# The last additions of expert rows moved from VectorE into the gathering DMA

### Which function is being tuned?

```python
def rmsnorm(x, g):
    xf = x.astype(jnp.float32)
    xf = xf * lax.rsqrt(jnp.mean(xf * xf, axis=-1, keepdims=True) + EPS)
    return xf.astype(x.dtype) * g
...
    y_buf = lax.map(run, (x_buf.reshape(n_blocks, MOE_BLOCK, D), blk_expert)).reshape(P, D)
    out = jnp.zeros((N, D), h.dtype).at[t_buf].add(y_buf * w_buf[:, None].astype(h.dtype))
...
        x = x + gt2[:, None, :] * hier_moe(h, w_router_group[l], w_router_expert[l], w_up[l], w_gate[l], w_down[l])
    return rmsnorm(x, g_norm_final)
```

### Which lines change?

Both gathers of a tile get `compute_op=ALU.add` and write to the residual rows `WF["x"][t]` in place of buffers of their own; the first waits for the load of these rows, the second for the first. VectorE's sixteen additions go, and ScalarE's square waits for the second gather itself. GpSimd takes root `t - 4` right behind the issue of second gather `t`, and the last four after the loop. VectorE finishes tile `t - 1` right behind the mean of tile `t`.

```diff
@@ -750,14 +750,16 @@
 
             steps(pool, lambda: rounds, step)
 
-            def rows_of(e, name, t):
+            def add_rows(e, t):
                 nc.gpsimd.indirect_dma_start(
-                    out=WF[name][t], out_offset=None, in_=y_dram,
-                    in_offset=bass.IndirectOffsetOnAxis(ap=srow[:, e, t:t + 1], axis=0)).then_inc(G(f"f_y{t}"), 16)
+                    out=WF["x"][t], out_offset=None, in_=y_dram,
+                    in_offset=bass.IndirectOffsetOnAxis(ap=srow[:, e, t:t + 1], axis=0),
+                    compute_op=ALU.add).then_inc(G(f"f_y{t}"), 16)
 
             pool.wait_ge(G("m_end"), 1)
             for t in range(T):
-                rows_of(0, "y1", t)
+                pool.wait_ge(G(f"ld_x{t}"), 32)
+                add_rows(0, t)
             pool.wait_ge(G("m_end"), 2)
 
             def f_root(t):
@@ -766,8 +768,10 @@
 
             for t in range(T):
                 pool.wait_ge(G(f"f_y{t}"), 16)
-                rows_of(1, "y2", t)
-            for t in range(T):
+                add_rows(1, t)
+                if t >= LAG:
+                    f_root(t - LAG)
+            for t in range(T - LAG, T):
                 f_root(t)
 
 
@@ -1052,7 +1056,7 @@
             own(A(small[:, 62:63], expo[:, 0:1], ACT.Copy), G("m_end"))
 
             for t in range(T):
-                act.wait_ge(G("f_sum"), t + 1)
+                act.wait_ge(G(f"f_y{t}"), 32)
                 own(A(WF["sq"], WF["x"][t], ACT.Square, accum_out=f_sq[t]), G("norm_sq"))
 
 
@@ -1658,13 +1662,7 @@
             low_hidden(count(rounds) - 1)
             down_rows(count(rounds) - 1, 1, place(count(rounds), TAIL, DOWN[1])[0])
 
-            for t in range(T):
-                dve.wait_ge(G(f"ld_x{t}"), 32)
-                dve.wait_ge(G(f"f_y{t}"), 16)
-                own.go(V.tensor_tensor(WF["x"][t], WF["x"][t], WF["y1"][t], ALU.add))
-            dve.wait_ge(G("m_end"), 2)
             dve.wait_ge(G("ld_gf"), 16)
-            own.wait()
             def f_finish(t):
 
                 xf = WF["x"][t]
@@ -1677,16 +1675,10 @@
                 own(V.tensor_scalar(f_ms[t], f_sq[t], 1.0 / D, EPS, ALU.mult, ALU.add), G("norm_ms"))
 
             for t in range(T):
-                xf = WF["x"][t]
-                dve.wait_ge(G(f"f_y{t}"), 32)
-                own(V.tensor_tensor(xf, xf, WF["y2"][t], ALU.add), G("f_sum"))
+                f_mean(t)
                 if t >= 1:
-                    f_mean(t - 1)
-                if t >= LAG:
-                    f_finish(t - LAG)
-            f_mean(T - 1)
-            for t in range(T - LAG, T):
-                f_finish(t)
+                    f_finish(t - 1)
+            f_finish(T - 1)
 
 
         @block.tensor
```

### What does the profiler show before the change?

The page is one execution under the profiler, slowest core; times in us unless marked ns, Lnnn a source line. Parts: engine busy times, 40 slices in busy tenths (PEclk is TensorE's granted clock), DMA queues, the critical chain, the costliest instruction groups (busy, mean ns, idle before and its releaser), DMA issues.

```text
span 1594.8 us, 21442 instructions
## 1 busy us (share of the span) xinstructions
PE 1424.1 (89%) x7372; PEld 1111.2 (70%) x7372; DVE 1096.2 (69%) x1471; ACT 906.3 (57%) x1220; POOL 271.8 (17%) x192
## 2 busy tenths in 40 slices
PE   4999999999999897788899956999999999999980
PEld 2785537888878785466666745888888888888860
DVE  2726996632467873533344465999999999999967
ACT  5514767879974103333445315777777777777732
POOL 0000102410010102100000002223322332223115
PEclk9999999999999897799999967999999999999995
DMA  9213544555524236111111137999999999999986
GB/s 361 85 53 115 176 132 169 189 211 211 178 80 143 64 125 222 53 60 67 53 53 47 40 125 265 388 398 402 404 404 396 396 394 400 400 396 396 393 330 257
DMA packets 99076, 360.14 MB, mean 226 GB/s; under 512 B 11448, under 2 KB 23992, under 8 KB 74304
## 3 DMA queue, kind: packets, MB, share of 16 engines
q1 hardware_dynamic: 74816, 292.13, 48.2%
q0 software_dynamic: 11264, 33.57, 6.1%
q10 hardware_dynamic: 12928, 33.56, 5.4%
HBM read 306.76 MB, written 60.83 MB: 230 GB/s over the span
## 4 chain that ended last, share of the span: by engine, by line
PE 75%; DVE 11%; ACT 5%; issue 3%; DMA 3%; POOL 2%; SPq 1%; DVEq 0%; ACTq 0%; POOLq 0%
PE PS L1698 19%; PE PS L1700 19%; PE PS L1699 19%; PE PS L1825 5%; PE PS L2043 2%; PE PS L1848 2%; PE PS L1937 1%; PE PS L1924 1%; DMA BIG<-in_w_ada 1%; DVE wlo L1543 1%; PE PS L1810 1%; ACT WK L931 1%; ACT KV L881 1%; PE PS L2018 1%; PE PS L2061 1%
## 5 line engine op out<-in xcount | busy, mean ns | idle before, releaser
L1543 DVE TENSOR_TENSOR wlo<-raw,whi 128x2048 fp32r<-128x2048 f32 x192 | 436.3, 2287 | 39.7 <-ACT whi L1001 38.1
L1001 ACT ACTIVATE whi<-raw 128x2048 fp32r<-128x2048 f32 x192 | 364.0, 1913 | 127.4 <-DVE WK L1626 80.9
L1698 PE MATMUL PS<-whi,xhi 128*128 128x512 f32 x512 | 204.0, 398 | 4.4 <-DVE xlo L1613 3.2
L1700 PE MATMUL PS<-whi,xlo 128*128 128x512 f32 x512 | 201.3, 393 | 0.0
L1699 PE MATMUL PS<-wlo,xhi 128*128 128x512 f32 x512 | 200.3, 391 | 0.0
L881 ACT ACTIVATE KV<-ACC,WK 128x1024 int8<-128x1024 f32 (+4 forms) x160 | 147.5, 926 | 24.7 <-DVE WK L1233 22.0
L725 POOL COPY wcol<-tw 128x1 f32 (+1 forms) x32 | 63.0, 1970 | 371.8 <-DVE WK L1647 371.8
L1698 PE MATMUL PS<-KVR,BIGR 128*128 128x512 f32 x304 | 120.4, 396 | 2.0 <-ACT WK L870 2.0
L1700 PE MATMUL PS<-KVR,BIGR 128*128 128x512 f32 x304 | 118.6, 390 | 0.0
L1699 PE MATMUL PS<-KVR,BIGR 128*128 128x512 f32 x304 | 118.3, 389 | 0.0
L1698 PEld LDWEIGHTS PS<-whi,xhi 128*128 128x128 f32 x512 | 97.2, 190 | 24.7 <-DVE xlo L1613 4.0
(11 more groups left out here) (325 smaller groups left out, 2795.6 us busy)
## 6 DMA issues: line engine op xcount, KB each, us to landing
raw<-in_w_gate SPq DMA_DIRECT2D x64, 1024.0 KB, 7.9
raw<-in_w_up SPq DMA_DIRECT2D x64, 1024.0 KB, 7.8
raw<-in_w_down SPq DMA_DIRECT2D x64, 1024.0 KB, 7.2
WK<-in_w_ada POOLq DMA_DIRECT2D x16, 1024.0 KB, 5.9
y_dram<-zero ACTq DMA_DIRECT2D x8, 2048.0 KB
y_dram<-WK ACTq DMA_DIRECT2D x32, 512.0 KB
KV<-in_w_in SPq DMA_DIRECT2D x5, 2048.0 KB, 9.2
KV<-in_x SPq DMA_DIRECT2D x16, 512.0 KB, 4.9
```

The lines of the kernel that those rows point to most:

```text
L1001: nc.scalar.activation(whi[:, slot], raw[:, q], ACT.Copy).then_inc(G("m_hi"), 1)
L1543: V.tensor_tensor(wlo[:, slot], raw[:, q], whi[:, slot].bitcast(F32), ALU.subtract)\
L1698: mm(out_, x_hi, w_hi, start=first, stop=False)
L1700: return mm(out_, x_lo, w_hi, start=False, stop=final)
```

### How fast was the old version?

| what | value |
|---|---|
| measured time, median of 3 | 1595.89 us |
| the profiled execution's own time | 1596.86 us |
| its span in the profile | 1594.8 us |
| PE / DVE / ACT / POOL busy | 89% / 69% / 57% / 17% of the span |
| share of DVE in the chain that ended last | 11% |
| second gathers issued (POOL L754) | 1561.29 to 1574.73 us |
| DVE busy from 1577 to 1589 us | 11.55 of 12.00 us |
| DVE L1664 and L1682, 1024-wide additions | 16, each 1.16 to 1.23 us |

### What happened to the run time?

New time over old: 1.0062, so slower.

The changed kernel takes 1606.25 us, the median of 6 runs (1602.92 to 1609.77), beside 1597.21 us (1593.76 to 1599.13) for the kernel before in the same rounds. The ratio is 1.0062, with a 95% interval of 1.0048 to 1.0076: about 9.9 us slower by the ratio (the two medians are 9.0 us apart). The profiled execution of after took 1609.77 us, its span is 1607.6 us. The forecast was 1592.5 us with a range of 1588 to 1604, so the measured time lies above the range.

A forecast was written before the change was run, and what follows sets the result against it. GpSimd's gather issue, then a full VectorE, bound the last 33 us. Full-rate adding gave 1590.1 to 1590.5 us, half rate about 1593.5; a case between, 1592.5 us, was taken, range 1588 to 1604.

The forecast's parts named there:

- VectorE is full at the end, and taking its additions away is a gain: From 1576.30 us to the last store at 1591.39 us VectorE is full; all sixteen additions leave it.
- 4 to 5 us if adding were as fast as copying: Kernel end: last gather issued at about 1576.6 us, landing at 1582.2, end at 1590.1 to 1590.5.
- four additions, 4.9 us, were put on the path: At the end, the last four of VectorE's sixteen additions lie on the path, 4.9 us; the others hide behind gathers.
- The adding gather may run at half the rate: Both gather rounds: an adding gather must also read its destination; 4.19 MB take 10.7 us at full rate, 21 at half.
- a case between them: Between full rate and half rate: 1592.5 us, a little over 3 us below 1595.89.
- At half the rate the end falls at about 1593.5 us: First gathers delay the last expert store by about 2 us, second end near 1585; a gain of 1 us.
- Three roots ahead of gathers 5, 6 and 7 delay them: Second gathers on GpSimd: three roots of about 1.5 us each stand ahead; last gather issued at about 1576.6 us.
- The strongest way to the other side: Adding at a third of the rate or worse: both rounds over 30 us, last expert store waits, about 1606 us.

### Why was the prediction wrong?

The main cause of the outcome: a gather that adds in the DMA holds the DMA engines 1.85 times as long as a plain one (a mean of 0.304 us for a packet in place of 0.165, about 205 GB/s in place of 392 with the engines full in both), and the end of this kernel has too little DMA time to spare for it. With the addition taken out of both gathers and all else as changed, the kernel took 1593.2 us, ratio 0.9978; with it 1606.25 us, ratio 1.0062. So the adding costs 0.0084 or 13 us, and the rest of the change would have given 3.5 us. (Below, the flag is the moment at which the last store of expert rows has landed and the second gathers may be issued, and a gather's reader is the first instruction that uses its rows. The first round is the eight gathers beside the last down projection, the second round the eight behind the flag.)

- **VectorE is full at the end, and taking its additions away is a gain: borne out.** The forecast had 4 to 5 us if adding were as fast as copying; the kernel with no addition anywhere showed 3.5 us, with 1.3 to 5.7 as the interval. VectorE's 3.93 us of finishes in a row at the end went, as forecast. One reading was wrong: four additions, 4.9 us, were put on the path, but behind the first finish at 1576.30 us the chain that ended last holds three (1577.62, 1580.39 and 1583.16 us), 3.7 us. The terms behind the forecast missed and made up for each other: the last gather was issued 13.2 us behind the flag, where about 15.8 were estimated, and read 8.0 us later in place of 5.6. The DMA engines, full from 1570 to 1584 us in that kernel (0.98), can account for the latter; no run tested it. GpSimd took 1.97 us to issue a gather beside a scaling on VectorE and 0.94 without, and the last gather was early all the same.
- **The adding gather may run at half the rate: right, but not taken as the case.** The forecast named the full and the half rate and took a case between them. The measured rate was half: 193 to 211 GB/s where adding gathers ran alone. The Trainium skill ("DMA: Bandwidth & Descriptors", "SDMA does more than copy") describes the addition as an elementwise reduction of two streams in the DMA engine. By that rule, these rates agree with a second stream that costs about as much as the first; no run tested it apart.
- **At half the rate the end falls at about 1593.5 us: this step failed.** From the issue of the last store of expert rows to the end of the span it allowed 37.7 us; the changed kernel took 48.65, 10.9 more. Three terms were too small, by 1.6, 3.8 and 5.2 us.
  - The flag behind the last store of expert rows came 3.6 us later (8.6 us in place of 5.0), where 2 us were forecast. With only the first gathers adding it also took 9.0 us, and with only the second ones 4.9: the store shares the DMA engines with the rest of the first round.
  - The second round was priced at its bytes over the rate, 21 us, so that it ended some 22 us behind the flag. With the output stores held back it took 26.0 us from flag to last reader: 8.5 us until the first tile is read, and seven more at 2.5 us. The time until the first landing, 5.6 us from issue for a plain gather, had been left out. For an adding one it was 6.1 us behind plain first gathers and had grown to 8.0 behind adding ones (8.8 in the changed kernel itself).
  - The output stores were left out as rivals for DMA time. Beside them the gathers landed 3.8 us apart instead of 2.5, and the last reader came 31.2 us behind the flag, 5.2 more. In the kernel before, the DMA engines were busy for 0.58 to 0.77 of the time from 1573 to 1589 us, and a 512 KB output store landed 2.6 us after its issue in the median; in the changed kernel it was 7.3. The Trainium skill ("DMA: Bandwidth & Descriptors", "Issuing engines are not separate DMA queues") says that DMAs from different issuers run on the same 16 engines and interleave. By that rule, the runs agree: holding the stores back moved the last landing forward by 5.2 us, the stores behind it took most of that back, and the time did not move (1606.21 us against 1606.25).
- **Three roots ahead of gathers 5, 6 and 7 delay them: true of the issue, worth at most little here.** With all roots behind the gathers the kernel took 1606.47 us. The last gather was issued 3.9 us earlier and then waited 16.0 us between issue and reader in place of 13.5, so that 1.4 us of it came through to the reader in the trace, and none to the measured time. The early roots put into the kernel before, with nothing else changed, gave 1597.83 us, ratio 1.0004 (0.9988 to 1.002).
- **The strongest way to the other side is a third of the plain rate or worse, with about 1606 us: the time was met, by another road.** It was put at a third of the rate, and half the rate was enough for it, so that this case's number was met by luck. A worst case built only on the disputed rate left out the sharing with stores.

The first round, which runs beside the last down projection, was forecast to cost 2 us at half the rate. Adding in the first gathers alone cost 5.4 us over no adding (ratio 1.0012 against 0.9978), since the round outlasted the projection and held back the store (3.9 us) and the gathers behind it (1.7 us at the last square). Adding in the second gathers alone cost 9.3 us (ratio 1.0036).

What stays open is why an adding gather takes 1.85 times as long, and whether the cost goes by the bytes or by the packet; every row gathered here has 4 KB.

### What carries over to other kernels?

Moving an addition from an engine into a DMA trades engine time for DMA time: a plain gather of 512 KB took 1.3 us of all DMA engines here (at 392 GB/s) and an adding one 2.5 (the distance of two landings), so that the addition cost 1.2 us of DMA time against 1.23 us of VectorE. The trade pays only where the DMA engines would stand idle. Ask first whether they have time to spare in that stretch, and sum all transfers of it, the stores at the end too, before looking at the order of issues. And price a round of transfers from the flag to its first landing plus the spacing of the others, not by bytes over the rate.

### What did the runs show of the hardware that was not expected?

- GpSimd's instruction for an indirect gather of 128 rows took 1.54 us when the gather adds and 0.94 us when it doesn't.
- The granted clock of TensorE plays no part in the 9.6 us that the kernels differ behind the last store of expert rows, since TensorE has finished before that store is issued.
- A 512 KB store issued by ScalarE took 8.6 us beside adding gathers and 5.0 us beside plain ones that were about to end.
